# GpSimd's DeltaNet products: four instructions of 128x128, one per head, or one of 128x512

## The edit

A helper called `by_head` issued each of GpSimd's products as four instructions, one per head, each on 128x128 values; the last one carried the semaphore increment. The helper goes, and each product becomes one `tensor_tensor` over 128x512 values (written as 128 x 4 x 128, where one operand is repeated through a stride of zero). The values, the order of the products, the waits and the increments stay. There are 80 products in the two layers.

```diff
-            def by_head(out_, in0, in1):
-                for hh in range(H):
-                    i = nc.gpsimd.tensor_tensor(out_[:, hh], in0[:, hh], in1[:, hh], ALU.mult)
-                return i
-
             for l in range(DEPTH):
...
                         rg, rb = row_parts[s][d]
-                        by_head(rg[:, :, :], bc(mat(M_TRI + d), 1, H), bc(gcol[:, t, 0, 4 * d:4 * d + 4], 2, P))
-                        dn_pool.mark(by_head(rb[:, :, :], bc(ident, 1, H), bc(gcol[:, t, 1, 4 * d:4 * d + 4], 2, P)),
+                        nc.gpsimd.tensor_tensor(rg[:, :, :], bc(mat(M_TRI + d), 1, H), bc(gcol[:, t, 0, 4 * d:4 * d + 4], 2, P), ALU.mult)
+                        dn_pool.mark(nc.gpsimd.tensor_tensor(rb[:, :, :], bc(ident, 1, H), bc(gcol[:, t, 1, 4 * d:4 * d + 4], 2, P), ALU.mult),
                                      "rows", s, d)
...
-                        dn_pool.mark(by_head(dn_m[n % 2][:, :, :], dn_at[:, :, :], bc(mat(M_LV + n), 1, H)),
+                        dn_pool.mark(nc.gpsimd.tensor_tensor(dn_m[n % 2][:, :, :], dn_at[:, :, :], bc(mat(M_LV + n), 1, H), ALU.mult),
                                      "mask", s, n)
...
-                            dn_pool.mark(by_head(out_, in0, in1), kind, s, d)
+                            dn_pool.mark(nc.gpsimd.tensor_tensor(out_, in0, in1, ALU.mult), kind, s, d)
```

## The program it belongs to

```python
diff = gc[..., :, None] - gc[..., None, :]
decay = jnp.where(tril, jnp.exp(jnp.where(tril, diff, 0.0)), 0.0)
a_mat = jnp.where(strict, jnp.einsum("nbhid,nbhjd->nbhij", k_beta, k) * decay, 0.0)
lhs = a_mat + jnp.eye(DN_CHUNK, dtype=jnp.float32)
value = lax.linalg.triangular_solve(lhs, v_beta, ...)
k_cumdecay = lax.linalg.triangular_solve(lhs, k_beta * jnp.exp(gc)[..., None], ...)
qk = jnp.einsum("nbhid,nbhjd->nbhij", q, k) * decay
# per chunk
v_new = value_i - kcd_i @ state
out = (q_i * jnp.exp(gc_i)[..., None]) @ state + qk_i @ v_new
k_w = k_i * jnp.exp(g_last[..., None] - gc_i)[..., None]
state = state * jnp.exp(g_last)[..., None, None] + jnp.einsum("bhcd,bhce->bhde", k_w, v_new)
```

## The kernel as it stood

| | |
|---|---|
| time, median of 3 runs | 1897.49 us (1895.14 to 1898.35) |
| the profiled execution | 1898.35 us, span 1896.5 us |
| TensorE matmul busy | 1849.8 us, 98% of the span |
| VectorE busy | 1452.5 us, 77% |
| ScalarE busy | 1120.7 us, 59% |
| GpSimd busy | 148.3 us, 8%, 323 instructions |
| chain that ended last | TensorE 89%, VectorE 9%, issue 1%, ScalarE 1% |

### One profiled run, no edit

One profiled execution on the slowest core, in us unless ns is written; L12 is line 12 of the kernel. 1 busy time (PEld: TensorE's weight loads), 2 busy tenths in 40 slices (PEclk: granted clock), 3 DMA queues, 4 the chain that ended last, 5 costly groups with the idle time before them and its releaser, 6 DMA issues.

```text
span 1896.5 us, 26478 instructions
## 1 busy us (share of the span) xinstructions
PE 1849.8 (98%) x10606; PEld 1570.9 (83%) x10606; DVE 1452.5 (77%) x1732; ACT 1120.7 (59%) x1241; POOL 148.3 (8%) x323
## 2 busy tenths in 40 slices
PE   8998999999999989989999999999999999999998
PEld 8996669999999967778888888888888888888886
DVE  8758767555458667666878889888898898898986
ACT  4645434433345635235777777777777777777775
POOL 0017050000000143310000000000000000000000
PEclk9999989999999999999999999999999999999999
DMA  8400005454444000144999999999999999999994
GB/s 305 156 29 1 1 34 201 146 176 170 142 178 158 34 16 1 34 147 173 365 347 357 351 356 351 342 357 350 353 355 344 352 350 350 369 349 366 354 363 171
DMA packets 64194, 443.53 MB, mean 234 GB/s; under 512 B 8172, under 2 KB 8204, under 8 KB 13632
## 3 DMA queue, kind: packets, MB, share of 16 engines
q1 hardware_dynamic: 62032, 437.87, 62.1%
q0 software_dynamic: 1760, 3.78, 0.6%
q10 hardware_dynamic: 272, 0.10, 0.0%
HBM read 440.66 MB, written 2.17 MB: 233 GB/s over the span
## 4 chain that ended last, share of the span: by engine, by line
PE 89%; DVE 9%; issue 1%; ACT 1%; DMA 0%; SPq 0%; DVEq 0%; ACTq 0%
PE ps L1956 24%; PE ps L1958 23%; PE ps L1957 23%; PE ps L1969 2%; DVE w_lo L1234 2%; DVE cacc L1326 2%; PE ps L2573 1%; PE ps L2389 1%; PE ps L2375 1%; PE ps L2194 1%; PE ps L2584 1%; PE ps L2241 1%; PE ps L2394 1%; PE ps L2279 1%; PE ps L2278 1%
## 5 line engine op out<-in xcount | busy, mean ns | idle before, releaser
L1291 DVE TENSOR_TENSOR m_lo<-raw,m_hi 128x2048 fp32r<-128x2048 f32 x336 | 768.4, 2289 | 135.8 <-ACT m_hi L869 135.6
L869 ACT ACTIVATE m_hi<-raw 128x2048 fp32r<-128x2048 f32 x336 | 644.1, 1918 | 269.0 <-PE ps L1958 268.9
L1956 PE MATMUL ps<-m_hi,xe_hi 128*128 128x512 f32 x896 | 358.5, 400 | 0.0
L1958 PE MATMUL ps<-m_lo,xe_hi 128*128 128x512 f32 x896 | 353.6, 395 | 0.0
L1957 PE MATMUL ps<-m_hi,xe_lo 128*128 128x512 f32 x896 | 353.5, 395 | 0.0
L1234 DVE TENSOR_TENSOR w_lo<-raw,w_hi 128x1024 fp32r<-128x1024 f32 (+1 forms) x164 | 183.7, 1158 | 108.1 <-ACT w_hi L834 108.1
L1956 PE MATMUL ps<-u_hi,w_hi 128*128 128x272 f32 x800 | 235.1, 294 | 7.3 <-DVE w_lo L1234 4.5
L1958 PE MATMUL ps<-u_lo,w_hi 128*128 128x272 f32 x800 | 231.4, 289 | 0.0
L1957 PE MATMUL ps<-u_hi,w_lo 128*128 128x272 f32 x800 | 230.4, 288 | 0.0
L834 ACT ACTIVATE w_hi<-raw 128x1024 fp32r<-128x1024 f32 (+1 forms) x164 | 159.4, 1002 | 115.7 <-PE ps L1958 106.0
L1958 PEld LDWEIGHTS ps<-m_lo,xe_hi 128*128 128x128 f32 x896 | 167.9, 187 | 41.1
(11 more groups left out here) (404 smaller groups left out, 2626.9 us busy)
## 6 DMA issues: line engine op xcount, KB each, us to landing
raw<-in_moe_units SPq DMA_DIRECT2D x336, 1024.0 KB, 4.9
raw<-in_dense_units SPq DMA_DIRECT2D x57, 1024.0 KB, 4.8
raw<-in_dense_units SPq DMA_DIRECT2D x16, 768.0 KB, 5.9
raw<-in_dense_units SPq DMA_DIRECT2D x8, 896.0 KB, 4.5
w_uq<-in_mla_w_uq SPq DMA_DIRECT2D x2, 768.0 KB, 4.4
mats<-in_c_mats POOLq DMA_DIRECT2D x1, 1216.0 KB, 10.9
h<-in_h_rows SPq DMA_DIRECT2D x2, 544.0 KB, 5.4
bias_rows<-bias_row POOLq DMA_DIRECT2D x1, 1088.0 KB, 26.0
```

The lines of the kernel that those rows point to most:

```text
L869: nc.scalar.activation(m_hi[k % RING][:, :], raw[:, slot, :], ACT.Copy).then_inc(m_hi_ready, 1)
L1291: V.tensor_tensor(m_lo[k % RING][:, :], raw[:, mslot(k), :], m_hi[k % RING][:, :].bitcast(F32), ALU.subtract).then_inc(m_lo_ready, 1)
L1956: mm(o, w[0], x[0], start=first, stop=False)
L1958: return mm(o, w[0], x[1], start=False, stop=last)
```

## A guess before measuring

TensorE was taken to bound the stage, so only its waits for GpSimd counted: 0.5 us per layer, 1 us in all, 1897.5 - 1 = 1896.5 us, between 1893.5 and 1899.5 us.

## On the chip

The edit cost 0.96% of the run time.

The changed kernel takes 1915.15 us (median of 4 runs, 1910.54 to 1918.44), against 1896.32 us for the kernel before in the same comparison: ratio 1.0096, 95% interval 1.0076 to 1.0116. It is slower by about 18 us (18.8 us between the medians, 18.2 us between the spans of the two profiled executions). The change touches 76 products (24 masks, 36 side products, 16 row products), not 80 as said ahead: the page after has 95 GpSimd instructions and the page before 323, three fewer for each of the 76.

The account below looks back on a forecast made before the run.

Parts of the forecast that it names:

- GpSimd's own time: On each of 80 GpSimd products: one long instruction takes about 1.35 us, 0.4 us less; some 30 us over both layers.
- That this saves next to nothing on the path: On TensorE's path: nearly all the saving falls into GpSimd's idle time, masks being made a level ahead; 0.5 us per layer.
- That only TensorE's waits for GpSimd count: In the DeltaNet stage: only moments when TensorE stands still for a GpSimd product count, 2.8 us in layer 0.
- The strongest way to the other side: Levels: long GpSimd instruction keeps VectorE from SBUF; 0.1 us each, some 4 us, 1901.5 us; slower by over 0.2%: 0.07.

## Review

### Why the prediction was wrong

The prediction was 1896.5 us, no change, with a range of 1893.5 to 1899.5 us; the kernel took 1915.15 us. The main cause: a VectorE instruction with two inputs in SBUF (the on-chip memory that holds the engines' operands), or one that scales from SBUF to SBUF, waits until the GpSimd instruction under way has ended, and the change made these instructions about three times as long (a mask product is one of 1.27 us, where it was four of 0.44 us). In the trace a VectorE product of one value per partition, 0.15 us when free, took up to 0.41 us before and up to 1.23 us after.

**GpSimd's own time.** It was said that one 128x512 product would take about 1.35 us and that some 30 us of GpSimd's busy time would go. Right in direction: the undisturbed product takes 1.27 us, and the busy time fell by 47 us, from 148.3 to 101.3 us, for 76 products and not 80. The working mixed two lengths: a quarter of the mean piece of 536 ns, three times, gives the 0.4 us, which was then taken off the undisturbed 1.76 us; with the undisturbed piece of 0.44 us it would have been 0.33 us and 1.43 us.

**That this saves next to nothing on the path.** Right: TensorE's waits for GpSimd were 2.8 us in layer 0, and they are gone after the change, without any gain in the sum. One reason given for it was misread. Of the 136.8 us that GpSimd waited ahead of its masks, 115.6 us were the four waits at the start of a step; between the levels it waited for TensorE for 21.1 us in all, so it was seldom idle just where VectorE works beside it.

**That only TensorE's waits for GpSimd count.** This is the step that failed. GpSimd acts on the end of the kernel in a second way: not by what it delivers, but by what it keeps from VectorE, for which TensorE waits in the same stage. In the DeltaNet stage of layer 0 TensorE's waits for VectorE's probabilities were one of 4.1 us before and are three with 6.8 us after; the old one, ahead of the first mask, shrank to 3.4 us, and a new one of 3.1 us stands behind the third of three held VectorE instructions. The kernel before showed the effect already: the small product took 0.35 us where it is 0.15 us when free, and its maximum, 414 ns, was near the length of one GpSimd piece, some 460 ns.

**The strongest way to the other side.** The holding of VectorE was named, with the right mechanism, but it stayed out of the sum of 1896.5 us; as the case for a slower kernel it was sized at 0.1 us a level and some 4 us in all, with a chance of 0.07. This is the term that was put at nothing. Measured, the kernel lost 18 us, and two things show how so much comes together. First, in the first step of a layer the GpSimd products stand three in a row, and three dependent VectorE instructions of the attention part each met a new one: 0.50, 0.35 and 0.61 us became 1.12, 1.21 and 1.47 us, 2.3 us in one place, where 0.1 us was assumed for a level. Second, TensorE then stood idle for 2.90 us (layer 0) and 3.07 us (layer 1), and the granted clock behind it fell to the 1.2 GHz level (0.50 to 0.52 in layer 1); eight products that took 1.23 us took 2.08 us, and in layer 1 the matmuls behind the wait took 5.5 us in place of 3.0. One level step went from 7.1 to 12.6 us in layer 0 and from 7.2 to 13.2 us in layer 1, which is 11.5 of the 18 us in two places (before it TensorE was some 1.5 us ahead in layer 0, a lead that is part of this).

**What the runs showed of the cause.** With pieces of 256 values per partition the kernel took 1903.55 us (+0.27%), with pieces of 64 values 1900.41 us (+0.10%, interval -0.01 to +0.21%; the kernel before took 1899.07 us beside these two), against +0.96% with 512, and the longest time of the small VectorE product followed the length of a piece: 0.28, 0.41, 0.69 and 1.23 us for 64, 128, 256 and 512 values. With only the side products long it took 1909.61 us (+0.55%), with only the masks long 1902.46 us (+0.21%), with only the row products long 1898.89 us (+0.07%, not told from nothing; the kernel before took 1895.66 us beside this one). With only the side products long, TensorE's new wait in layer 0 was 0.78 us, and no lower clock came behind it; with only the masks long it did not wait for the probabilities there. The wait of 2.90 us came with neither group alone. With TensorE's idle time ahead of the wait filled by products that nothing reads, the eight products behind it took 1.23 us again; the whole kernel took 1911.25 us, which the spread does not separate from the changed kernel.

**Which VectorE instructions are held.** Those with an input in PSUM (the memory that TensorE's products go to) are not: the update of the inverse by a product from PSUM, 24 times in the levels, has the same times before and after (min/median/max ns, after):

```profile
L1667 DVE TENSOR_TENSOR dn_TT<-dn_TT,ps x24: 672/686/691, 166.2 to 840.2; 128x512 f32<-128x512 f32 x24
```

Before it was 671/687/692 ns. After the change only 5 of the 24 run beside a GpSimd product, before it 12, and all take 0.67 to 0.69 us. Nor is a reciprocal held that reads one small operand in SBUF: it runs beside a long GpSimd product seven times, at 0.15 us each. Held are the products with two inputs in SBUF and the scaling of `pr` from SBUF to SBUF. Not every one of them lost by the change: the 128x512 product with two inputs in SBUF at the start of a step took 1.37 us beside the short pieces of the first mask and takes 1.09 us now. The Trainium skill, SBUF — State Buffer, section "Who interferes with whom", has VectorE's second port pair in common with GpSimd, as an exclusive lock; its section "SBUF: two separate sides" adds that the lock is held for a whole instruction, and that a VectorE instruction takes part in it in a two-port mode, or with two SBUF inputs while the GpSimd instruction reads SBUF. The trace agrees, with 1.23 us for a product that needs 0.15 us while a GpSimd instruction of 1.27 us runs. That it is the port, and not something else that the two engines have in common, no run here tells apart.

**What stays open.** The clock's share of the 18 us was shown at one place and not for the whole kernel. Between the two profiled executions TensorE's idle time grew by 8.5 us and its busy time by 9.7 us (from 1849.8 to 1859.5 us) for the same 10606 matmuls; but low stretches come and go without the change too (granted clock 0.71 in 154 to 157 us before, 1.00 after), so 9.7 us is no measured price of the waits. Whether long products that finish as late as the short ones would cost the same was not tried; the runs with other piece lengths changed length and finishing time together. Against the finishing time as the cause speaks VectorE's timeline, in which the held instructions end with GpSimd's.

### What to carry to other kernels

Fewer, longer instructions on GpSimd are not free when VectorE works beside it: count as well what VectorE will meet, and compare the length of a GpSimd instruction with that of the VectorE instructions on the path. Look in the trace for VectorE instructions with a maximum far above their minimum at the same shape; the difference, set beside the length of a GpSimd piece, gives an estimate of what a longer piece will cost ahead of any run. Where a dependent chain of VectorE instructions and a row of GpSimd instructions coincide, the price falls due once for each link. The idle time that it makes on TensorE can cost nearly as much again through the clock: here 2.5 us behind a wait of 3.07 us.

### What the runs showed of the hardware that was not expected

Pieces can also be too short for one VectorE instruction. With GpSimd's products cut into pieces of 64 values per partition, the scaling of latent attention's probabilities from SBUF to SBUF, 0.36 us when free, took 3.56, 4.30 and 3.65 us in three of its 20 times, ten and more GpSimd pieces long, while GpSimd issued pieces of about 0.3 us without a gap; TensorE waited 5.0 us for it in all. One of the three, then GpSimd in the same stretch:

```profile
257.65 3.56 DVE L1592 TENSOR_SCALAR pr<-ss,cols 88x272 f32<-88x272 f32 x1
```

```profile
257.04 2.25 POOL L772 TENSOR_TENSOR dn_M<-dn_AT,mats 128x64 f32<-128x64 f32 x8
259.26 2.96 POOL L772 TENSOR_TENSOR dn_QE<-qkv,dn_QE 128x64 f32<-128x64 f32 x10
```

In the same kernel the product of one value per partition with two SBUF inputs never took more than 283 ns, and the same scaling took 0.36 us at 262.10 us, with GpSimd still issuing such pieces. It looks as if the scaling lost its turn to one short piece after another in these three cases; that, and why it did so only there, is not shown. It may be the reason that eight pieces are no faster than four, which was not tested.
